# Group norm, gate and first loads of the last stage inside the mixing loop of an 8-core hybrid block, and a new order of odd slots

## The diff under test

- Half of the group norm moves into iteration 9: 14 heads between its slots, the last 2 heads at its end. The gate matmuls run in its slot 14, between the `wb` matmuls, and these are spread one to a slot. The multiplication by the gate ends the mixing stage, as do the splits of the first two weight units, whose buffers (and some of the mixing stage's) are now shared by both stages.
- The loads of the gate matrix, of four of the gain rows, of `x` and of the first two units are issued in the mixing stage; only three gain rows are still loaded in the last one.
- In iterations 0 to 8 filler comes first in the odd slots 1 to 11, and last in the even ones as before.

```diff
@@ steps_at
+PE_LAST = {n: [f"wb{n}"] for n in range(12)}
+PE_LAST.update({13: ["wb12", "wb13"], 14: ["gate"], 15: ["wb14", "wb15"]})
...
     if slot > 11:
         return filler + state + found
+    if slot % 2 and i <= PAIRS:
+        return filler + state + found
     return state[:1] + found + state[1:] + filler
@@ mixing stage, sync
         for n in range(B_UNITS):
             load_b_unit(n)
+
+        product_done(sp, "QE", PAIRS)
+        sp.dma_start(e.kq_tok[:], gain_row_of(e, ROW_LNB)).then_inc(e.ln_in, 16)
+        sp.dma_start(e.f_rows[:], gain_row_of(e, ROW_LNW)).then_inc(e.ln_in, 16)
+        sp.dma_start(e.inverse[:], d["gate_up2"][:, 0]).then_inc(e.gup_in, 16)
+        sp.dma_start(e.b_lower[:], d["gate_up2"][:, 1]).then_inc(e.gup_in, 16)
+        for u, name in enumerate(("l1", "l2")):
+            product_done(sp, name, PAIRS)
+            sp.dma_start(raw_slot(e, u), d["units"][u]).then_inc(e.u_in[u], 16)
+        sp.dma_start(pre_cross, gain_row_of(e, ROW_PRE_CROSS)).then_inc(e.gains_in, 16)
+        sp.wait_ge(odd_mm, PAIRS)
+        sp.dma_start(e.kt_tok[:], d["x_win"][OWN:, :]).then_inc(e.x_in, 16)
+        sp.dma_start(e.v_tok[:], gain_row_of(e, ROW_POST_MIX)).then_inc(e.gains_in, 16)
@@ mixing stage, tensor
+            elif name == "gate":
+                pe.wait_ge(e.gup_in, 32)
+                pe.wait_ge(sg_made, 2)
+                for h in range(2):
+                    mm(banks[h], e.sgate[:, 0], e.inverse[:, hs[h]], start=True, stop=False)
+                    last = mm(banks[h], e.sgate[0:32, 1], e.b_lower[0:32, hs[h]], start=False, stop=True)
+                last.then_inc(done, 1)
@@ mixing stage, scalar
+                if i == LAST and slot == 4:
+                    group_factor(0)
                 if slot == 12 and i >= 2:
                     scan("Y", i)
+                if i == LAST and slot == 13:
+                    unit_high(0)
+                    group_factor(1)
+                    unit_high(1)
@@ mixing stage, vector
+VEC_LAST = {0: ["sum", "mean", "center"], 1: ["square"], 3: ["var"], 5: ["scale"], 7: ["gain"], 9: ["add"]}
...
+                if i == LAST:
+                    for name in states:
+                        state(name, i)
+                    for name in VEC_LAST.get(slot, ()):
+                        group_norm(0, name)
+                    continue
...
+        for name in GN_STEPS[:GN_STEPS.index("var") + 1]:
+            group_norm(1, name)
+        gated(0)
+        for name in GN_STEPS[GN_STEPS.index("var") + 1:]:
+            group_norm(1, name)
+        gated(1)
+        for u in range(SPLITS):
+            unit_low(u)
@@ last stage, tensor
-            pe.wait_ge(gup_in, 16)
-            for h in range(2):
-                mm(e.ps[h], e.sgate[:, 0], gup[:, 0, half(h)], start=True, stop=False)
-                last = mm(e.ps[h], e.sgate[0:32, 1], gup[0:32, 1, half(h)], start=False, stop=True)
-            last.then_inc(gate_mm, 1)
-
-            transposed(e.y_tok, y_gated, 0, yT_mm)
+            transposed(e.y_tok, None, 0, yT_mm)
@@ last stage, scalar
-            act.dma_start(gup[:], d["gate_up2"]).then_inc(gup_in, 16)
-            load_rows((ROW_LNB, ROW_LNW), rows_in)
...
-            act.dma_start(x[:], d["x_win"][OWN:, :]).then_inc(x_in, 16)
-            load_rows((ROW_POST_MIX, ROW_PRE_CROSS, ROW_POST_CROSS), rows_in2)
+            for n in (ROW_POST_CROSS, ROW_PRE_FFN, ROW_POST_FFN):
+                act.dma_start(rows[n], gain_row_of(e, n)).then_inc(rows_in, 16)
```

More of the change, by code:

```diff
@@ L125 @@
 PLACES.update({name: [X_] for name in ("k", "pT0", "pT1", "own", "kk", "TB", "TK", "D32", "ownF", "KE", "H", "mT0", "ga", "wb")})
-PLACES.update({name: [T_] for name in ("A", "B", "v", "TQ", "X32", "F", "ownQ", "mT1", "gb")})
+PLACES.update({name: [T_] for name in ("A", "B", "v", "TQ", "X32", "F", "ownQ", "mT1", "gb", "gate")})
 PLACES.update({name: [U_] for name in ("avT", "TV", "up0", "up1", "ak", "Y", "ownK", "QE", "mk0", "mk2", "mv0", "mv2")})
@@ L207, in hybrid_block @@
         e.const_in, e.ext_out, e.bias_out = e.sem("const_in", "ext_out", "bias_out")
+        e.w_raw = e.sb("w_raw", [P, RAWS, KT, P])
+        e.w_hi, e.w_lo = (e.sb(n, [P, SPLITS, KT, P], F32R) for n in ("w_hi", "w_lo"))
+        e.inverse, e.b_lower, e.f_rows, e.kt_tok, e.kq_tok, e.v_tok = (e.sb(n, [P, D]) for n in ("inverse", "b_lower", "f_rows", "kt_tok", "kq_tok", "v_tok"))
+        e.eps = e.sb("eps", [P, 2])
+        e.eps_set = e.sem("eps_set")
+        e.u_in = [e.sem(f"u_in{s}") for s in range(RING)]
+        e.u_high, e.u_low = e.sem("u_high", "u_low")
+        e.gup_in, e.ln_in, e.x_in, e.gains_in = e.sem("gup_in", "ln_rows_in", "x_own_in", "gain_rows_in")
         with ExitStack() as mix:
@@ L218, in hybrid_block, with raw_slot, high_slot, low_slot @@
         tail_phase(e)
+def raw_slot(e, u):
+    slot = u % RING
+    if slot < RAWS:
+        return e.w_raw[:].rearrange("p s k n -> p s (k n)")[:, (slot + BLOCKS) % RAWS]
+    return e.ring[:, slot - RAWS]
+def high_slot(e, k):
+    slot = k % SPLIT_RING
+    return e.w_hi[:].rearrange("p s k n -> p s (k n)")[:, slot] if slot < SPLITS else e.u_high_ring[:, slot - SPLITS]
+def low_slot(e, k):
+    slot = k % SPLIT_RING
+    return e.w_lo[:].rearrange("p s k n -> p s (k n)")[:, slot] if slot < SPLITS else e.u_low_ring[:, slot - SPLITS]
+def gain_row_of(e, n):
+    return bass.AP(tensor=e.d["g_rows"].tensor, offset=n * D, ap=[[0, P], [1, D]])
 def skew_bias(e, eng, i):
@@ L411, in mix_phase @@
     lam = sb("chunk_decay", [P, 3, NC])
-    Km, Qm, Vm = (sb(n, [P, NT, P]) for n in ("kt_tok", "kq_tok", "v_tok"))
+    Km, Qm, Vm = (t[:].rearrange("p (t m) -> p t m", m=P) for t in (e.kt_tok, e.kq_tok, e.v_tok))
     A32, AT = (sb(n, [P, NB, B32]) for n in ("a_blocks", "a_below"))
     X32 = A32
-    T, Bs, FA = (sb(n, [P, NB, C]) for n in ("inverse", "b_lower", "f_rows"))
+    T, Bs, FA = (t[:].rearrange("p (n c) -> p n c", c=C) for t in (e.inverse, e.b_lower, e.f_rows))
     A_lane = sb("a_lanes", [P, B32, B32])
@@ L440, in mix_phase @@
     mem_st = sb("mem_stats", [P, 6])
+    gst = sb("group_stats", [P, 4, 2 * PAIRS])
     const = lambda c, n=P: e.consts[:, c:c + n]
@@ L475, in mix_phase @@
         "bias_masked", "top_made", "exp_made", "parts_made", "probs_scaled", "v_kept", "own_made", "first_maps", "odd_mm")
+    gn, gn_ln, gn_root, bonus_made, y_gated = e.sem("gn", "gn_ln", "gn_root", "bonus_made", "y_gated")
+    LAST = PAIRS + 1
+    of_pairs = [slice(0, D - P), slice(D - P, D)]
+    of_heads = [slice(0, 2 * PAIRS - 2), slice(2 * PAIRS - 2, 2 * PAIRS)]
+    heads = lambda ap: ap.rearrange("p (h n) -> p h n", n=N)
+    gn_at = lambda part, name: len(GN_STEPS) * part + GN_STEPS.index(name) + 1
+    pre_cross = e.h_own[:].rearrange("p k t -> p (k t)")[:, 0:D]
     made = lambda name, n: len(PRODUCTS) * n + PRODUCTS.index(name) + 1
@@ L644, in _ @@
                     split_after("ak", i)
+        for part in range(2):
+            pool.wait_ge(yv_mm, PAIRS - 1 + part)
+            bonus = e.bonus[:, of_heads[part]].rearrange("p (h n) -> p h n", n=1).broadcast_to([P, 14 if part == 0 else 2, N])
+            own_v = e.v_own[:, of_pairs[part]]
+            tt(heads(own_v), heads(own_v), bonus, ALU.mult).then_inc(bonus_made, 1)
+            pool.wait_ge(e.ln_in, 32)
+            pool.wait_ge(bonus_made, 2 * part + 1)
+            tt(own_v, own_v, e.kq_tok[:, of_pairs[part]], ALU.add).then_inc(bonus_made, 1)
     @block.tensor
@@ L1099, in next_pair, with group_factor, unit_high @@
                 go(a[:], a[:], ACT.Identity, scale=param(i, KIS), bias=less(i, KIS)).then_inc(am_made, 1)
+        def group_factor(part):
+            act.wait_ge(gn, gn_at(part, "var"))
+            go(gst[:, 2, of_heads[part]], gst[:, 1, of_heads[part]], ACT.Ln, scale=1.0 / N, bias=e.eps[:, 1:2]).then_inc(gn_ln, 1)
+            act.wait_ge(gn_ln, part + 1)
+            go(gst[:, 3, of_heads[part]], gst[:, 2, of_heads[part]], ACT.Exp, scale=-0.5).then_inc(gn_root, 1)
+        def unit_high(u):
+            act.wait_ge(e.u_in[u], 16)
+            go(high_slot(e, u), raw_slot(e, u), ACT.Copy).then_inc(e.u_high, 1)
         def memory(name, i):
@@ L1158, in _ @@
                         next_pair(name, i)
+                if i == LAST and slot == 0:
+                    nc.scalar.preload_act_table_set(EXP_SET)
+                    act.wait_ge(e.eps_set, 2)
+                if i == LAST and slot == 4:
+                    group_factor(0)
                 if slot == 12 and i >= 2:
                     scan("Y", i)
+                if i == LAST and slot == 13:
+                    unit_high(0)
+                    group_factor(1)
+                    unit_high(1)
                 if i == PAIRS:
@@ L1255, in memory, with group_norm, gated, unit_low @@
                 shift_own(e.sgate[:, part - 1], e.par[:, Q_LORA + part:Q_LORA + part + 1], name, i)
+        def group_norm(part, name):
+            cols, of = of_pairs[part], of_heads[part]
```

(104 more changed lines are left out.)

33 lines of the change are left out of this document (9 added, 24 removed).

## The computation

```python
def rwkv7_time_mix(p, ...):           # p: part of the joint input projection
    ...                               # r, k, v, decay, a, kk from p
    g = sigmoid(zg) @ gate_up
    y = wkv7_scan(rh, heads(decay), kh, vh, kk, ah)
    mu = mean(y, axis=-1)             # group norm over the 64 values of a head
    var = mean(square(y - mu), axis=-1)
    y = (y - mu) * rsqrt(var + GROUP_NORM_EPS)
    y = y * lnx_w + lnx_b
    bonus = sum(rh * kh * bonus_scale, axis=-1) * vh
    return (y + bonus) * g

def reference(x, mem, ...):           # D_MODEL = 1024, SEQ = 1024, 16 heads
    h = rms_norm(x, g_pre_mix)
    p_rwkv, q, k, v, z_ga, z_gb = split(h @ w_in)
    y_a = rwkv7_time_mix(p_rwkv, ...)
    y_b = chunk_attention(q, k, v, rel_bias)
    mixed = sigmoid(z_ga) * (y_a @ w_branch_a) + sigmoid(z_gb) * (y_b @ w_branch_b)
    x = x + rms_norm(mixed @ w_out, g_post_mix)
    ...                               # cross-attention into memory
    ...                               # SwiGLU with 2816 hidden units
    return x
```

## The kernel as it stood

| what | before |
|---|---|
| median of 3 runs | 928.55 us (924.82 to 934.43) |
| profiled execution, its own time | 924.38 us |
| span of its slowest core | 922.3 us |
| TensorE, VectorE, ScalarE, GpSimd busy | 92%, 57%, 47%, 23% of the span |
| last matmuls of the mixing stage start | at 715.19 us |
| copy of the last `y_tok` starts | at 715.61 us |
| TensorE busy, granted clock, 720 to 730 us | 5.44 of 10 us, 0.50 |
| TensorE busy, granted clock, 730 to 740 us | 4.66 of 10 us, 0.50 |
| TensorE busy, granted clock, 560 to 580 us | 19.93 of 20 us, 1.00 |
| TensorE's waits, 180 to 600 us | 1.4 us in all |

### Profiler output for the unedited kernel

How to read it: one execution, slowest core, us unless ns; L and a number is a source line. 1 busy time by engine, 2 the same in 40 slices (tenths; PEclk the granted TensorE clock), 3 DMA queues, 4 the chain that set the end, 5 groups by cost and what they waited for, 6 DMA issues and landing times. The chain is left out here.

```text
span 922.3 us, 20576 instructions; the slowest of 8 cores (903.3 to 922.3 us)
## 1 busy us (share of the span) xinstructions
PE 849.3 (92%) x8834; PEld 692.3 (75%) x8834; DVE 529.6 (57%) x1067; ACT 436.9 (47%) x673; POOL 214.6 (23%) x98
## 2 busy tenths in 40 slices
PE   2699899999999999999999999999969379899997
PEld 2578679879879878878878878856865157589986
DVE  3612584684674765467468468355011485578886
ACT  5435464454355355356355346344110234377775
POOL 0323625324414513511811811600000200100000
PEclk9899999999999999999999999999999677878888
DMA  8332222112212212212211220363460895379994
GB/s 251 82 115 84 75 72 90 53 56 82 75 55 82 77 55 81 77 55 61 91 61 50 60 72 24 111 241 121 136 213 18 263 316 211 117 242 334 317 339 164
DMA packets 37945, 117.06 MB, mean 127 GB/s; under 512 B 4032, under 2 KB 5072, under 8 KB 37728
## 3 DMA queue, kind: packets, MB, share of 16 engines
q1 hardware_dynamic: 31504, 101.07, 33.6%
q10 hardware_dynamic: 6352, 14.69, 5.0%
HBM read 115.17 MB, written 5.82 MB: 131 GB/s over the span
## 5 line engine op out<-in xcount | busy, mean ns | idle before, releaser
L660 PE MATMUL banks<-act_hi,w_hi 128*128 128x512 f32 (+1 forms) x528 | 201.7, 382 | 6.9 <-PEq L230 6.3
L661 PE MATMUL banks<-act_lo,w_hi 128*128 128x512 f32 (+1 forms) x528 | 187.3, 355 | 0.0
L662 PE MATMUL banks<-act_hi,w_lo 128*128 128x512 f32 (+1 forms) x528 | 186.8, 354 | 0.0
L593 POOL TENSOR_TENSOR w_lo<-w_raw,w_hi 128x1024 fp32r<-128x1024 f32 x31 | 74.3, 2398 | 256.5 <-ACT w_hi L959 256.5
L660 PEld LDWEIGHTS banks<-act_hi,w_hi 128*128 128x128 f32 x528 | 100.1, 190 | 31.8 <-issue 18.1
L1732 DVE TENSOR_TENSOR tail_w_low<-tail_w_ring,tail_w_high 128x704 fp32r<-128x704 f32 (+1 forms) x102 | 101.0, 1014 | 18.4 <-ACT tail_w_high L1624 17.9
L662 PEld LDWEIGHTS banks<-act_hi,w_lo 128*128 128x128 f32 x528 | 100.3, 190 | 12.0
L661 PEld LDWEIGHTS banks<-act_lo,w_hi 128*128 128x128 f32 x528 | 100.5, 190 | 11.0 <-issue 1.9
L1624 ACT ACTIVATE tail_w_high<-tail_w_ring 128x704 fp32r<-128x704 f32 (+1 forms) x102 | 89.5, 890 | 38.4 <-PE banks L1494 30.0
L1267 DVE TENSOR_TENSOR lane_products<-a_lanes,inverse_lanes 128x126 f32<-128x126 f32 (+22 forms) x248 | 75.7, 305 | 6.6
L1269 DVE TENSOR_TENSOR inverse_lanes<-inverse_lanes,lane_products 128x126 f32<-128x126 f32 (+22 forms) x248 | 63.7, 257 | 8.5
(11 more groups left out here) (312 smaller groups left out, 1624.9 us busy)
## 6 DMA issues: line engine op xcount, KB each, us to landing
w_raw<-in_wblocks SPq DMA_DIRECT2D x59, 512.0 KB, 3.6
tail_w_ring<-in_units SPq DMA_DIRECT2D x46, 512.0 KB, 10.4
tail_w_ring<-in_ffn_units SPq DMA_DIRECT2D x64, 352.0 KB, 5.8
bias_scratch<-ext_scratch SPq DMA_DIRECT2D x8, 640.0 KB
bias<-bias_scratch ACTq DMA_DIRECT2D x8, 640.0 KB, 4.1
x_tok<-in_x_win SPq DMA_DIRECT2D x8, 512.0 KB, 12.5
w_raw<-in_mix_units SPq DMA_DIRECT2D x8, 512.0 KB, 4.5
tail_gain_rows<-in_g_rows ACTq DMA_DIRECT2D x7, 512.0 KB, 14.8
```

The source lines that it names most:

```text
L593: tt(wlo[:, n % SPLITS], loaded(pool, *SPLIT_BLOCKS[n]), whi[:, n % SPLITS].bitcast(F32), ALU.subtract).then_inc(w_lo, 1)
L660: mm(to, whi[:, s, kt], e.hi[:, kt, cols], start=kt == 0, stop=False)
L661: mm(to, whi[:, s, kt], e.lo[:, kt, cols], start=False, stop=False)
L662: last = mm(to, wlo[:, s, kt], e.hi[:, kt, cols], start=False, stop=kt == KT - 1)
```

## A guess before measuring

TensorE was taken to bound the mixing loop, a chain of loads and VectorE work the last stage's start. About -15 us there and +12 us in the loop gave -3 us: 925 us, within 911 to 937.

## Timing with the edit

Run time went up by 5.1%.

The changed kernel takes 978.8 us (median of 4 runs) against 928.03 us: a ratio of 1.0508, 95% interval 1.0464 to 1.0553, so 5% slower. The profiled execution took 977.65 us, with a span of 975.7 us on its slowest core, core 0. In some runs of a kernel, here in two of the four, one die is disturbed and the time is longer; every ratio in this document leaves such runs out.

A forecast was written before the change was run, and what follows sets the result against it.

The forecast's parts named there:

- no change as the likeliest case: Whole kernel: time within 1% of before, chance 0.49, against 0.33 for faster and 0.18 for slower by over 1%.
- The waits named ahead: Mixing loop, odd slots: TensorE waits about 1.5 us for `h0`, 1.3 us for `up1`, perhaps 0.5 us for `TV` and `bon`.
- The saving that was set against them: Mixing loop: six fewer changes between fp32 and filler matmuls, about 0.15 us each, set against the new waits.
- an idle stretch was priced at its own length: Mixing loop: new waits less fewer matmul changes, net 1.5 to 2.5 us in each of seven or eight iterations.
- The loop was forecast 12 us longer: Mixing loop: the net loss over seven or eight iterations, about +12 us.
- The start of the last stage: From the mixing stage's end: first weight product earlier and merge no longer queued behind late gain rows, together about -15 us.
- the 13 us of the forecast: Start of the last stage: first weight product starts near 727 instead of 739.94, 13 us earlier.
- The 2 to 3 us more that the merge was to bring: Last stage: the merge no longer queues behind late gain rows, saving another 2 to 3 us.

## Afterwards

### Why the prediction was wrong

Forecast were 925 us, within 911 to 937 us, with no change as the likeliest case; measured were 978.8 us, a ratio of 1.0508.

**The main cause: the new order in the odd slots**, in which the large projection matmuls (the filler) come first and the short steps last. With it TensorE, the bound of the mixing loop, waits at four short steps in every iteration until another engine has emptied the PSUM place that the step needs. The order alone, put into the kernel before, made it 4.7% slower (965.0 us, ratio 1.0474). The changed kernel without it took 913.0 us (ratio 0.9915), and of the four waits a single one of 0.4 us was left between 146 and 650 us. The effect has two parts, the waits and a lower clock behind them.

**The waits named ahead were there, and their sizes nearly right.** They come from short steps that now stand side by side and share a place. Forecast were 1.5 us for `h0`, 1.3 us for `up1` and 0.5 us for `TV` and `bon` together. The profile has 1.8, 1.2 and 0.3 us (`TV` alone) in each iteration.

**A fourth wait was missed, 1.7 us for `TB`.** The forecast looked at steps that had become neighbours. `TB` is not one of them: it has more filler ahead of it than before. But the place that it needs is emptied by VectorE, which takes its work in a fixed order. Rows of VectorE in the changed kernel (most of the steps that invert the chunk matrices left out), then one of GpSimd, both of core 0:

```profile
520.77 0.42 DVE L1420 TENSOR_TENSOR own_rows<-banks,consts 128x256 f32<-128x256 f32 x1 [2.37 <-PE banks L742]
...
524.47 2.52 DVE L1401 TENSOR_TENSOR inverse_lanes<-inverse_lanes,lane_products 128x110 f32<-128x110 f32 x1
...
527.10 0.74 DVE L1264 SCALAR_TENSOR_TENSOR v_cm<-banks,par,v_cm 128x512 f32<-128x512 f32 x1
...
528.42 1.27 DVE L1331 TENSOR_SCALAR gates<-banks 128x512 f32<-128x512 f32 x2
```

```profile
524.44 2.42 POOL L648 TENSOR_TENSOR w_lo<-w_raw,w_hi 128x1024 fp32r<-128x1024 f32 x1 [17.96 <-ACT w_hi L1029]
```

VectorE sat idle for 2.37 us until `own` came, a step that now stands behind the filler of slot 7. Then it runs inversion steps, the shift of `v` and the step that empties the place (`gates`) one behind the other; this ends at 529.7 us, when `TB` starts. One inversion step among them takes 2.52 us. It starts 0.03 us behind the start of a weight split on GpSimd and ends 0.13 us behind its end. Seven such steps stand in the trace of each of the eight cores, all within 0.05 us of the start and 0.14 us of the end of a split, and no inversion step of 0.3 us lies within a GpSimd row. With the old order, with filler first in slot 1 only and in slots 3, 9 and 11 only, the longest of these inversion steps took 0.30 us on every core, and there was no wait for `TB`; with the new order alone in the kernel before, seven on each core took 2.5 us again, and `TB` waited. An estimate from these rows: at 0.27 us, the time of the same step with the old order, `gates` would end 2.25 us sooner, and the wait of 1.71 us would be gone. By these rows the wait comes from VectorE's work having moved onto GpSimd's split. No run kept the two apart, so this is read from the traces and not shown by a change. The reorder of slot 1 alone, and of slots 3, 9 and 11, made no wait for `TB`; that slot 7 makes it, and not slot 5, wasn't tried.

**The saving that was set against them doesn't show.** About 0.15 us for each of six fewer changes between filler and fp32 matmuls were counted, 0.9 us an iteration. Where the clock does not fall, an iteration of the changed kernel lasts 76.5 us and one with the old order 71.5 us: 5.0 us more, and the four waits come to 5.1 us. With filler first in slots 3, 9 and 11 only it lasts 71.8 us: three fewer changes, 0.3 us more, as long as its wait for `TV`.

**The step that failed worst: an idle stretch was priced at its own length.** The loop was forecast 12 us longer. In the changed kernel the four waits come to 12.9 + 10.2 + 7.4 + 2.0 = 32.5 us on core 0, but from iteration 1 to iteration 8, measured at the step `X32` that comes once in each, it takes 565.4 us there, against 511.6 us with the old order (core 5): 53.8 us more. The other 21 us are two things. In the first six of the seven iterations core 0 takes 39.8 us more, with 30.4 us of waits: about 9 us come from a lower clock behind waits. The last takes 13.9 us more, with 2.1 us of waits, and most of its other 12 us is the clock of 0.81 told below.

Behind an idle wait for `h0` the granted clock read 0.54 and 0.60 over 4 us, that is, near 1.2 GHz of 2.4. Two runs isolate this. With filler first in slot 1 only, which leaves just this wait, the kernel took 934.5 us (ratio 1.0128), about 20 us over the old order for 12.9 us of waiting. With seven matmuls that nobody reads put into this same wait, it took about 926 us (924.1 and 928.4 us, a ratio of about 1.005) and the clock stayed at 1.00 on every core from the first `X32` on through iteration 7. So it is the idleness of TensorE in the wait that brings the clock down, and that made about 7 of the 20 us. The 7 us rest on two runs; in the traces the seven iterations took 524.5 to 534.2 us with the idle wait and 521.8 to 524.1 us with the filled one.

The Trainium skill describes such falls in "TensorE: Matmul & The Clock Gate", section "A second HAM failure mode: psum-queue depth-cycling": short idle times between groups of matmuls, as PSUM banks are cycled, let the clock swing between half and full rate. The trace agrees for this kernel: with filler first in slot 1 only, core 4 read 1.00 ahead of the wait and 0.50 behind it, and there was no fall once the wait was filled. But core 3 stayed at 1.00 behind the same wait of the same iteration.

**A part of the loss hangs on a third reading of the clock.** Core 0 of the changed kernel, from 642 us on (us, busy us of PE, PEld, DVE, ACT and POOL, granted clock, DMA share, GB/s):

```profile
642.00:648.00 6.00, 5.25 (x17) 2.12 (x15) 2.34 (x2) 0.00 (x0) 0.00 (x0) 0.92 1.02 272
648.00:654.00 6.00, 4.90 (x142) 4.91 (x143) 2.80 (x7) 1.73 (x4) 0.00 (x0) 0.63 0.66 229
654.00:700.00 46.00, 44.93 (x213) 26.44 (x208) 22.21 (x79) 19.42 (x31) 0.00 (x0) 0.81 0.37 117
700.00:730.00 30.00, 29.93 (x250) 25.07 (x249) 0.69 (x1) 3.60 (x8) 1.69 (x1) 0.81 0.31 104
```

Behind the wait for `h0` of iteration 8 the clock came back to 0.81 only and stayed there. From 654 to 700 us cores 0, 1, 6 and 7 read 0.81 to 0.83, the other four 0.97 to 1.00. The kernel before had this too, but later: 0.81 from 860 to 910 us on core 6. The Trainium skill, same page, section "Seeing it yourself", names 13/16 of the full clock (0.8125) for a whole die once three of its cores run dense matmuls. The value agrees with the trace; that it holds a whole die does not: cores 0 and 1 read 0.81 from 654 to 700 us, cores 2 and 3 of the same die 0.97 and 1.00. Here the measurement decides.

The two ratios of the parts multiply to 0.9915 * 1.0474 = 1.0385, against 1.0508 measured for the whole; the missing 1.2% is 11 us. The cores at 0.81 lose about as much: from `X32` of iteration 7 to that of iteration 8 they take 92.2 to 94.3 us and the other four 83.3 to 87.5 us (83.2 to 85.1 us on all cores with the new order alone in the kernel before, which read 1.00 from 660 to 700 us), and from the first `wb` matmul to the transposes of `y` 32.2 us against 27.9 to 28.4 us. What brings the 0.81 on, and whether it belongs to this kernel or to these executions, no run tells; the whole and its parts were also timed apart, with the kernel before at 928.0 us for the whole and 922.3 us for the parts. This part stays open.

**The start of the last stage: right up to the transposes, wrong behind them.** About 15 us were forecast, measured were 0.85% of the time, 8 us, with the old order restored and all else as changed. From the first `wb` matmul to the transposes of `y` it takes 27.8 to 28.9 us there, against 40.1 to 42.6 us before: the 13 us of the forecast. The 2 to 3 us more that the merge was to bring turned into a loss of about 5 us. All weight units but the first two are loaded from the barrier on, and TensorE now asks for them 13 us sooner, so that it waits for split units. From the first transpose of `y` to the last of the merged rows it took 20.7 to 23.1 us before and 25.0 to 29.8 us then. With the old order and the three gain rows loaded behind the first weight product it was 18.1 to 23.3 us and the kernel took 906.8 us (ratio 0.9836).

### What to carry to other kernels

A reorder of the bounding engine's work has to be checked at both ends of every shared buffer: not only whether two neighbours now share a place, but what the engine that empties it has in its queue, when that gets its inputs, and which work of a third engine it then falls on: here a step of 0.27 us took 2.5 us beside a split on GpSimd. Where the bounding engine is TensorE, price an idle stretch at its length and at what the clock does behind it; a matmul that nobody reads, put into the wait, tells the two apart in one run. Measure the parts of a change alone: here a gain of 0.85% (1.6% with three loads moved) was hidden under a loss of 4.7%.

### What the runs showed of the hardware that was not expected

- In this kernel an idle stretch of about 1.8 us was enough to bring TensorE to half clock, but not each time: in the same iteration of the same run core 4 fell to 0.50 and core 3 stayed at 1.00. From the first to the eighth `X32` core 4 took 9.7 us more.
- Seven added 512-column matmuls in each of seven iterations made a kernel faster, a ratio of about 1.005 against 1.0128.
- A VectorE step that takes 0.27 us elsewhere took 2.52 us when it started 0.03 us behind a GpSimd split of 2.42 us.
- The granted clock of 0.81 held for over 75 us on core 0 (654 to 730 us), while cores 2 and 3 of its die stood at 0.97 and 1.00 in the first 46 us of it.
